# Sample rows of the value projections on four column tiles with a selection sum, and the expert biases' split in four steps

## The diff under test

For the 8 sample rows, `v` and `zv` are no longer computed as a third row tile. `vs` and `zvs` multiply the last 32 token columns by the weights, contraction step k on column tile k % 4; ScalarE takes the bank to `sample_v`, and `vsz` and `zvz` add the four groups by a product with `sample_sum`. The steps stand in another order, in which the `zu` products each come one sample earlier and a weight block's last use is by row tile 1. The step `bias` becomes four steps, one behind each of branch b's first four pairs of products. The value rows' store waits for the steps `vsz` as well.

```diff
-    s += [("v", t, 0) for t in range(3)] + [("v", t, 1) for t in range(3)]
+    s += [("vs", 0), ("v", 0, 0), ("vsz", 0), ("v", 1, 0), ("vs", 1), ("v", 0, 1), ("vsz", 1), ("v", 1, 1)]
...
-    big = [("zv", t) for t in range(3)] + [("zu", m) for m in range(4)]
-    s += [("qs", 0), ("qs", 1), ("qcs",), big[0], ("qrest",), ("vts",), ("qlow",), ("selfb",)]
-    big = big[1:]
+    s += [("qs", 0), ("qs", 1), ("qcs",), ("zv", 0), ("qrest",), ("vts",), ("qlow",), ("selfb",)]
+    big = [[("zvs",), ("zv", 1)], [("zvz",), ("zu", 0)]] + [[("zu", m)] for m in range(1, 4)]
     for b in range(NS):
         if b == 3:
             s += [("norm_v",)]
         s += [("sk", b), ("skc", b)]
         if b < len(big):
-            s += [big[b]]
+            s += big[b]
...
     for br in "cb":
-        if br == "b":
-            s += [("bias",)]
         for m in range(KD):
             s += [("p", br, m), ("g", br, m)]
+            if br == "b" and m < 4:
+                s += [("bias", m)]
...
-LAST_USE = {("kc", 3): 0, ("vc", 1): 1, ("q", 3): 2, ("k", 1): 3, ("k", 5): 4, ("v", 2, 0): 5, ("v", 2, 1): 6, ("qc", 3): 7,
-            ("zv", 2): 8, ("zu", 3): 9}
+LAST_USE = {("kc", 3): 0, ("vc", 1): 1, ("q", 3): 2, ("k", 1): 3, ("k", 5): 4, ("v", 1, 0): 5, ("v", 1, 1): 6, ("qc", 3): 7,
+            ("zv", 1): 8, ("zu", 3): 9}
...
+        sample_v = uT[:, :, :].rearrange("p a b -> p (a b)")[:, 0:1024].rearrange("p (n c) -> p n c", n=2)
...
# TensorE
+                elif kind == "vs":
+                    n, = a
+                    w, c = weights(f"v{n}"), (512, 256)[n]
+                    for k in range(KD):
+                        r = slice(k % 4 * E, (k % 4 + 1) * E)
+                        last = mm(o[r, 0:c], hT[:, k, NT - E:NT], w[:, k, 0:c], k < 4, k >= 4)
+                elif kind == "vsz":
+                    n, = a
+                    taken(pe, "vs", n)
+                    c = (512, 256)[n]
+                    last = mm(o[0:NS, 0:c], sample_sum, sample_v[:, n, 0:c])
+                elif kind == "zvs":
+                    w = weights("zv")
+                    for k in range(KD):
+                        r = slice(k % 4 * E, (k % 4 + 1) * E)
+                        last = mm(o[r, :], hT[:, k, NT - E:NT], w[:, k, :], k < 4, k >= 4)
+                elif kind == "zvz":
+                    taken(pe, "zvs")
+                    last = mm(o[0:NS, :], sample_sum, sample_v[:, 0, :])
...
# VectorE
                 elif kind == "bias":
-                    dve.wait_ge(s_kvout, 16 * 12)
-                    V.memset(xparts[0:PARTS * E, 0, 2, :], 0.0)
...
-                    dve.wait_ge(s_bhi, 1)
-                    V.tensor_tensor(brow, brow, bias[0:E, 0:2 * D], ALU.subtract).then_inc(s_bres, 1)
-                    dve.wait_ge(s_bmid, 2)
-                    V.tensor_tensor(bias[2 * E:3 * E, 0:2 * D], brow, flat_qk.bitcast(BF16)[0:E, 0:2 * D], ALU.subtract).then_inc(s_bias, 1)
+                    part, = a
+                    if part == 0:
+                        dve.wait_ge(s_kvout, 16 * 12)
+                        V.memset(xparts[0:PARTS * E, 0, 2, :], 0.0)
...
+                    elif part == 1:
+                        dve.wait_ge(s_bhi, 1)
+                        V.tensor_tensor(brow, brow, bias[0:E, 0:2 * D], ALU.subtract).then_inc(s_bres, 1)
+                    elif part == 3:
+                        dve.wait_ge(s_bmid, 2)
+                        V.tensor_tensor(bias[2 * E:3 * E, 0:2 * D], brow, flat_qk.bitcast(BF16)[0:E, 0:2 * D], ALU.subtract).then_inc(s_bias, 1)
...
# ScalarE
                 elif kind == "bias":
+                    part, = a
+                    if part == 0:
+                        act.wait_ge(s_brow_in, 16)
+                        act.wait_ge(s_vaout, 16)
+                        A.copy(bias[0:E, 0:2 * D], brow).then_inc(s_bhi, 1)
+                    elif part == 1:
+                        act.wait_ge(s_bres, 1)
+                        A.copy(flat_qk.bitcast(BF16)[0:E, 0:2 * D], brow).then_inc(s_bmid, 1)
+                    elif part == 2:
+                        A.copy(bias[E:2 * E, 0:2 * D], brow).then_inc(s_bmid, 1)
```

More of the change, by code:

```diff
@@ L159, in schedule @@
     return s
-ROTATING = {"vec", "wsp", "rel", "sbias", "memT", "kc", "xT", "vc", "kct", "q", "k", "v", "kt", "qc", "qs", "qcs", "vts",
-            "selfb", "skc", "zv", "zu", "vat", "sp", "p", "g", "ssum", "svb", "svc", "svbt", "svct", "wos", "wo", "woz", "xt", "rt", "lg", "pos"}
-LAST_USE = {("kc", 3): 0, ("vc", 1): 1, ("q", 3): 2, ("k", 1): 3, ("k", 5): 4, ("v", 2, 0): 5, ("v", 2, 1): 6, ("qc", 3): 7,
-            ("zv", 2): 8, ("zu", 3): 9}
+ROTATING = {"vec", "wsp", "rel", "sbias", "memT", "kc", "xT", "vc", "kct", "q", "k", "v", "vs", "vsz", "kt", "qc", "qs", "qcs", "vts",
+            "selfb", "skc", "zv", "zvs", "zvz", "zu", "vat", "sp", "p", "g", "ssum", "svb", "svc", "svbt", "svct", "wos", "wo", "woz", "xt", "rt", "lg", "pos"}
+LAST_USE = {("kc", 3): 0, ("vc", 1): 1, ("q", 3): 2, ("k", 1): 3, ("k", 5): 4, ("v", 1, 0): 5, ("v", 1, 1): 6, ("qc", 3): 7,
+            ("zv", 1): 8, ("zu", 3): 9}
 for _n, _br in enumerate("acb"):
@@ L533, in _ @@
             pool.dma_start(dst, kvc).then_inc(s_kvcout, 16)
-            taken(pool, "v", 2, 1)
+            taken(pool, "v", 1, 1)
+            taken(pool, "vsz", 0)
+            taken(pool, "vsz", 1)
             taken(pool, "kt", 2, 1)
@@ L665, in _ @@
                 elif kind == "vts":
-                    taken(pe, "v", 2, 1)
+                    taken(pe, "vsz", 0)
+                    taken(pe, "vsz", 1)
                     for i in range(NH // 2):
@@ L1062, in _ @@
                 elif kind == "norm_v":
-                    taken(dve, "zv", 2)
+                    taken(dve, "zv", 0)
+                    taken(dve, "zv", 1)
+                    taken(dve, "zvz")
                     for t, (_, tn) in enumerate(TILES):
@@ L1246, in _ @@
                 elif kind == "bias":
-                    dve.wait_ge(s_kvout, 16 * 12)
-                    V.memset(xparts[0:PARTS * E, 0, 2, :], 0.0)
[L1250 to L1254, removed]
-                    dve.wait_ge(s_bhi, 1)
-                    V.tensor_tensor(brow, brow, bias[0:E, 0:2 * D], ALU.subtract).then_inc(s_bres, 1)
-                    dve.wait_ge(s_bmid, 2)
-                    V.tensor_tensor(bias[2 * E:3 * E, 0:2 * D], brow, flat_qk.bitcast(BF16)[0:E, 0:2 * D], ALU.subtract).then_inc(s_bias, 1)
+                    part, = a
+                    if part == 0:
+                        dve.wait_ge(s_kvout, 16 * 12)
+                        V.memset(xparts[0:PARTS * E, 0, 2, :], 0.0)
+                        V.memset(small[:, 0:880], 0.0)
+                        V.memset(lowest[0:SLOTS, :], -3.4028234663852886e38)
+                        V.memset(lowest[SLOTS:2 * SLOTS, :], -LIMIT)
+                        V.tensor_copy(before_b[:], before)
+                        V.tensor_copy(ones_b[:], ones[:])
+                    elif part == 1:
[4 more added lines that the diff above has]
+                        V.tensor_tensor(bias[2 * E:3 * E, 0:2 * D], brow, flat_qk.bitcast(BF16)[0:E, 0:2 * D], ALU.subtract).then_inc(s_bias, 1)
                 elif kind == "lg":
@@ L1437, in _ @@
                     take(v_tok[0:tn, t, n2 * 512:n2 * 512 + w], o[0:tn, 0:w], "v")
-                elif kind == "zv":
-                    t, = a
+                elif kind == "vs":
+                    take(sample_v[:, a[0], :], o, "v") if a[0] == 0 else take(sample_v[:, 1, 0:256], o[:, 0:256], "v")
+                elif kind == "vsz":
+                    w = (512, 256)[a[0]]
+                    take(v_tok[0:NS, 2, a[0] * 512:a[0] * 512 + w], o[0:NS, 0:w], "v")
+                elif kind == "zvs":
+                    take(sample_v[:, 0, :], o, "zv")
+                elif kind in ("zv", "zvz"):
+                    t = a[0] if kind == "zv" else 2
                     tn = TILES[t][1]
```

## The computation

```python
h = rmsnorm(x, norm_mix)
q_b, k_b, v_b, z_u, z_v, q_c, gate_logits = jnp.split(h @ w_in, IN_SPLITS, axis=-1)
u = jax.nn.gelu(z_u)
v = layernorm(jax.nn.gelu(z_v), ln_v_g, ln_v_b)
a_out = chunk_spatial_gate(u, v, w_spatial, b_spatial)
# b_out: dilated window attention over q_b, k_b, v_b; the sample rows attend over caches
# c_out: cross attention of q_c into 256 memory tokens, or the cached ones
merged = sig(g_A) * (a_out @ w_branch_a) + sig(g_B) * (b_out @ w_branch_b) + sig(g_C) * (c_out @ w_branch_c)
x = x + merged @ w_out
# for each of the 32 experts e, on the rows routed to it:
gate, up = jnp.split(xb @ w_gate_up[e] + b_gate_up[e], 2, axis=-1)
y = (jnp.minimum(gate, 7) * sigmoid(1.702 * gate) * (jnp.clip(up, -7, 7) + 1)) @ w_down[e] + b_down[e]
```

## Where the time went without the edit

| what | us | how to read it |
|---|---|---|
| median of 3 runs | 1454.2 | what the change is measured by |
| profiled execution | 1459.66 | the run that left the trace |
| its span | 1457.9 | first to last recorded instruction; all starts below count from its beginning |
| PE busy in 95 to 130 us (value projections) | 35.00 of 35.00 | granted clock 1.00, DMA share 0.42 |
| PE busy in 172 to 240 us (rest of the key scores) | 41.33 of 68.00 | granted clock 0.75, DMA share 0.82 |
| PE busy in 400 to 425 us (start of branch b) | 18.16 of 25.00 | granted clock 0.86, DMA share 1.07 |
| PE busy in 600 to 1400 us (experts) | 782.93 of 800.00 | granted clock 1.00, DMA share 1.01 at 422 GB/s |

### One profiled run, no edit

The page is one execution under the profiler, slowest core; times in us unless marked ns, Lnnn a source line. Parts: engine busy times, 40 slices in busy tenths (PEclk is TensorE's granted clock), DMA queues, the critical chain, the costliest instruction groups (busy, mean ns, idle before and its releaser), DMA issues.

```text
span 1457.9 us, 19742 instructions
## 1 busy us (share of the span) xinstructions
PE 1347.7 (92%) x7723; PEld 639.4 (44%) x7723; DVE 374.7 (26%) x836; ACT 247.2 (17%) x400; POOL 60.2 (4%) x101
## 2 busy tenths in 40 slices
PE   6999948996989699999999999999999999999995
PEld 5676427663864334334333433343333333343333
DVE  3001665330122522122122212221222212221223
ACT  2010211220112311112111111111112111111112
POOL 1021121111000000000000000000000000000000
PEclk9999977998999899999999999999999999999998
DMA  9366884649596599999999999999999999999993
GB/s 342 139 238 234 321 278 157 223 166 332 190 373 273 192 399 421 423 422 422 423 421 422 422 421 423 422 421 422 422 422 422 422 422 422 422 422 422 422 422 150
DMA packets 84586, 515.13 MB, mean 353 GB/s; under 512 B 8451, under 2 KB 9563, under 8 KB 34608
## 3 DMA queue, kind: packets, MB, share of 16 engines
q1 hardware_dynamic: 77648, 493.69, 83.6%
q0 software_dynamic: 6576, 20.25, 4.4%
q10 hardware_dynamic: 336, 0.82, 0.2%
HBM read 511.21 MB, written 47.52 MB: 383 GB/s over the span
## 4 chain that ended last, share of the span: by engine, by line
PE 66%; DMA 22%; DVE 4%; SPq 4%; issue 2%; ACT 1%; POOL 0%; DVEq 0%; ACTq 0%
PE psum L567 63%; DMA weights<-in_w_gate_up 19%; SPq L442 4%; PE psum L570 3%; DMA weights<-in_cache_mem_kv 3%; DVE qk L1351 1%; DMA weights<-in_w_mem_kv 1%; POOL weights L513 0%; DVE weights L1057 0%; DVE pair L1199 0%; DVE weights L1051 0%; DVE samp L1053 0%; ACT th L1499 0%; DVE x L1376 0%; DVE samp L1061 0%
## 5 line engine op out<-in xcount | busy, mean ns | idle before, releaser
L567 PE MATMUL psum<-weights,wsp 128*64 128x512 f32 x2048 | 491.8, 603 | 14.8 <-DMA weights<-in_w_gate_up 14.1
L567 PE MATMUL psum<-weights,merged 128*64 128x512 f32 (+2 forms) x1152 | 272.8, 595 | 1.5 <-issue 1.5
L567 PEld LDWEIGHTS psum<-weights,wsp 128*64 128x64 f32 x2048 | 127.5, 136 | 266.3 <-issue 178.5
L1321 DVE TENSOR_TENSOR hT<-psum,hT 128x264 f32<-128x264 f32 x264 | 101.8, 428 | 529.1 <-PE psum L567 528.9
L567 PE MATMUL psum<-hT,weights 128*128 128x264 f32 x704 | 171.0, 401 | 20.3 <-DVE weights L1057 13.2
L567 PEld LDWEIGHTS psum<-hT,weights 128*128 128x128 f32 x704 | 138.0, 198 | 49.8 <-DVE weights L1057 14.0
L567 PEld LDWEIGHTS psum<-weights,merged 128*64 128x64 f32 (+2 forms) x1152 | 89.6, 140 | 156.4 <-issue 148.1
L567 PE MATMUL psum<-bT,merged 64*128 64x264 f32 x528 | 94.2, 434 | 1.1 <-ACT merged L1576 0.7
L1557 ACT COPY bT<-psum 128x264 f32<-128x264 f32 x33 | 12.5, 378 | 483.7 <-PE psum L570 483.7
L1351 DVE TENSOR_SCALAR qk<-psum,lowest 128x512 f32<-128x512 f32 x64 | 48.1, 751 | 162.4 <-PE psum L567 159.0
L567 PEld LDWEIGHTS psum<-bT,merged 64*128 64x128 f32 x528 | 39.8, 184 | 106.7 <-issue 103.8
(11 more groups left out here) (260 smaller groups left out, 705.9 us busy)
## 6 DMA issues: line engine op xcount, KB each, us to landing
weights<-in_w_gate_up SPq DMA_DIRECT2D x256, 1024.0 KB, 26.1
weights<-in_w_down SPq DMA_DIRECT2D x128, 1024.0 KB, 25.0
out<-in_cache_win_kv SPq DMA_DIRECT2D x8, 4094.0 KB, 21.0
weights<-in_w_in SPq DMA_DIRECT2D x13, 2048.0 KB, 11.8
weights<-in_cache_mem_kv POOLq DMA_DIRECT2D x16, 512.0 KB, 8.6
out<-in_cache_win_kv SPq DMA_DIRECT2D x2, 4088.0 KB, 26.5
weights<-in_cache_win_kv POOLq DMA_DIRECT2D x48, 128.0 KB, 6.1
weights<-in_w_mem_kv SPq DMA_DIRECT2D x2, 2048.0 KB, 17.4
```

Source lines behind the costliest of these rows:

```text
L567: return nc.tensor.matmul(out, lhsT, rhs, start=start, stop=stop, **kw)
L1321: V.tensor_tensor(acc[:, c, :], p_a[j % 2][part], acc[:, c, :], ALU.add).then_inc(s_acc, 1)
```

## Forecast, written ahead of the run

TensorE's order was taken to bound the mixer, with key loads and VectorE also holding the key scores; 6.3 + 3 + 7.5 = 16.8 us, less about 0.8, gives 16 us: 1438 us, 8 in 10 between 1431 and 1446.

## Timing with the edit

Run time stayed within half a per cent, down by 0.30%.

The changed kernel takes 1451.2 us (median of 7 runs, 1448.2 to 1453.2); the kernel before, beside it, takes 1454.5 us. The ratio is 0.9970 with a 95% interval of 0.9957 to 0.9983: 3.3 us faster, where 16 us were forecast, and outside the range of 1431 to 1446. The two profiled spans, 1457.9 and 1449.6 us, differ by 8.3 us, mostly because the profiled execution of the kernel before ran above its median: from the last spatial products (223.47 us) to branch c's products (355.77 us) it took 132.3 us, and the seven other traces of this study take 127.0 to 129.8 us there.

What follows compares the result with a forecast made beforehand.

Steps and rivals of the forecast that it cites:

- the mixer's time comes off the end: Experts' end: it hangs on the weight stream, which starts when the mixer frees its places, so mixer savings shorten the end.
- The prediction's way to no gain: Mixer to experts: crowded cache copies delay key loads and first expert chunks; end stays about 1455 us; same 0.03, slower 0.03.
- the sample rows' value projections on four column tiles save 6.3 us: Mixer, value projections: 4.2 us for `v`'s first block, 2.1 us for its second, where TensorE never idles.
- new waits on PSUM banks: Deduction from the summed savings: about 0.8 us for new bank waits.
- the bias step in four pieces saves 7.5 us: Branch b: 8.6 us of waiting and slower products go; the second step may overrun by about 1 us.
- the zv part saves 3 us, between 0.5 and 5,: Key scores: `zv` saves 4.2 us of products, but among the key scores, so 3 us is counted.
- may be out of these keys' way: Key scores: block load and cache copy behind `zv` start earlier, perhaps clearing keys a later sample awaits for 5.05 us.
- the new order of products does little by itself: Key scores: `zvs` delays the second sample, `zvz` lets the third start a little earlier; no separate size given.

## Looking back

### Why the prediction was wrong

The main cause of the small gain: the change lets two copies of window caches, 4 MB each, start earlier, in front of key loads on which VectorE then waits. These copies are issued behind loads of weight blocks on SyncE's queue, and a block is loaded when the last use of an earlier block, whose place it takes, is done. The zv part moves the last uses of the `zv` and `zu` blocks forward, to the second row tile of `zv` and one sample earlier. So the copies start at 162.9 and 196.0 us instead of 175.0 and 208.7, and the fourth and the last sample's keys are issued 5.2 and 5.7 us behind them. These loads take 18.5 and 19.3 us, and VectorE waits 19.4 us for keys in all, where it waited 10.5. With the two copies alone held back by 8 to 11 us, no product moved and no block load held, the kernel took 1437.4 us: 18.9 us less than the kernel before, where the whole change saves 3.3.

By the traces nearly all of the harm is the second copy's. The waits for the last two samples' keys grew from 5.4 to 15.4 us, as this copy came to stand ahead of both loads; before the change it started behind the first of them and 0.8 us ahead of the other. The wait behind the first copy went from 5.05 to 3.95 us. With both copies held, the wait behind the first was still 3.42 us, and the last two samples' waits were 2.61 us in all. The two copies were held back only together, so no run sets them apart.

Step by step:

- **That the mixer's time comes off the end** was right. The kernel before with the bias split alone was 9.6 us faster (1446.4 against 1456.0), so a gain ahead of the experts is not given back in their weight stream. The prediction's way to no gain named cache copies, crowded into a shorter mixer, that delay the key loads and the expert stream's first chunks. The first happened, because the copies were let go earlier. Of the second there is no sign: the first weights of the experts are issued at 419.86 us instead of 427.57.
- **That the sample rows' value projections on four column tiles save 6.3 us** was right in mechanism. A sample tile of 512 columns took 6.95 us between evictions and takes 1.88 in four column tiles, and its selection sum 1.03. The Trainium skill's page "TensorEngine Tiling (Array Packing)", in "Theoretical Speedup", gives up to 4 times for a dimension of at most 32; the trace agrees, 6.95 to 1.88 is 3.7 times. The value projections became 5.6 us shorter, 0.7 less than the 6.3; the sum took off 0.8 us for new waits on PSUM banks, and no run sets these apart. In the time of the kernel, this part shows as the 3.1 us between 12.7 (with the sample tiles of `v` and the bias split) and 9.6 (with the bias split alone), known to a few microseconds only.
- **That the bias step in four pieces saves 7.5 us** was right: a wait of 6.73 us became one of 0.85, and the slower products behind it went. The stretch in which it lies, from branch c's products to the experts, took 6.7 to 7.8 us less in the traces; alone the split was worth 9.6 us of the kernel's time, which the runs cannot tell from 7.5.
- **That the zv part saves 3 us, between 0.5 and 5,** failed, in its sign. The prediction said that the block load and the cache copy behind `zv`, started earlier, "may be out of these keys' way". They came into the way of others. With the zv part undone and the rest kept the kernel took 1443.3 us, 12.7 less than the kernel before; with it, 3.3 less. So the part counted as +3 cost about 9.4. The prediction looked at the one late key load that the trace showed and asked whether it would be relieved; it did not set the copies' new start beside the issue of each of the six key loads, and the copy that the last use of the `zu` block lets go, which now comes one sample earlier and did most of the harm by the traces, stands in no term of its sum. In the kernel before, the first copy met the fifth sample's keys, but the layer norm of `v` and the fourth sample's scores kept VectorE at work for most of their 19.1 us: 5.05 us of waiting were left. While the last sample's keys came, VectorE had only the seventh sample's scores left to do, and the wait was 11.2 us.
- **That the new order of products does little by itself** (the sample product delays the second sample, the third starts a little earlier) held: the second sample's scores start 11.1 us after the first's, where it was 10.0, the third's 16.4 after, where it was 17.7. With the changed order and the copies held, the time is the best of all.

The Trainium skill's page "DMA: Bandwidth & Descriptors" says in "Issuing engines are not separate DMA queues" that transfers started on the scalar, sync or gpsimd engine run on the same 16 DMA engines and interleave. The trace agrees in so far as keys on GpSimd's queue take 18.5 to 19.3 us when SyncE's queue has issued a 4 MB copy 5.2 to 5.7 us ahead.

What stays open: holding the copies also takes away waits that the kernel before had (10.5 us became 6.0), so the 18.9 us are not all the change's own; the kernel before with held copies was not run. With the copies issued earlier instead, ahead of the key scores, the kernel before stayed at 1455.2 us and the changed one took 1444.8, because their backlog then met the third sample's keys (15.8 and 20.8 us to land).

### What to carry to other kernels

A shorter stage, or an earlier last use of a buffer, also starts every transfer that is queued behind it earlier: list those transfers with their sizes, and set each new start beside the issue times of the loads on which the next stage waits. Bulk copies that nobody waits for should be tied to a point of the schedule by a wait of their own, behind the urgent loads, and not to whatever buffer comes free. And when a change with three parts gains less than its parts promise, run it with one part undone: the part that was counted as a small gain may be the loss.

### What the runs showed of the hardware

How long a small load took went with how far behind a big copy on another queue it was issued. In five cases the keys' last load (512 KB) was issued 5.2 to 5.7 us behind a 4 MB copy, and took 18.5 to 19.4 us; at 1.5 us behind the copy it still took 17.5 us (keys at 172.86, copy at 171.36, in the kernel with the copies held). At 1.1 us behind it took at most 14.2 us (keys at 173.05, copy at 171.97, with the block loads held too; VectorE used them at 187.23 us without a wait). In three cases at 0.7 to 0.8 us behind it, it took 8.4 to 9.5 us (in the kernel before: keys at 209.47, copy at 208.66, 9.1 us). With no copy just ahead it took as little as 4.5 us. So about a microsecond in the order of issue was worth some 8 us of landing time; why, no run shows.
